# A decoder block with 32 experts: each expert's token load takes 96 rows in place of 128

**Profiler page.** How to read it: one execution, slowest core, us unless ns; L and a number is a source line. 1 busy time by engine, 2 the same in 40 slices (tenths; PEclk the granted TensorE clock), 3 DMA queues, 4 the chain that set the end, 5 groups by cost and what they waited for, 6 DMA issues and landing times.

```text
span 1778.4 us, 35422 instructions
## 1 busy us (share of the span) xinstructions
PE 1670.4 (94%) x14793; PEld 930.9 (52%) x14793; DVE 1012.6 (57%) x2453; ACT 442.4 (25%) x1072; POOL 211.8 (12%) x311
## 2 busy tenths in 40 slices
PE   5999999999999999999999999987999999999990
PEld 3455444544444545555455545545777775555550
DVE  2486526555555354443544435555778877776754
ACT  5120324333444212222122121112222122122110
POOL 3030000000110222202222051010000000000003
PEclk9999999999999999999999999988999999999995
DMA  9377218001211110101101176489899999999997
GB/s 350 120 265 252 71 71 263 25 24 32 63 48 52 47 33 16 33 21 31 34 16 33 56 292 232 148 284 370 330 425 427 426 427 426 429 427 427 429 422 303
DMA packets 109014, 363.70 MB, mean 205 GB/s; under 512 B 12890, under 2 KB 56840, under 8 KB 96428
## 3 DMA queue, kind: packets, MB, share of 16 engines
q1 hardware_dynamic: 86256, 282.70, 41.0%
q10 hardware_dynamic: 15708, 54.73, 8.4%
q0 software_dynamic: 6960, 25.04, 3.8%
HBM read 316.42 MB, written 58.74 MB: 211 GB/s over the span
## 4 chain that ended last, share of the span: by engine, by line
PE 80%; DMA 14%; DVE 3%; POOL 1%; issue 1%; ACT 1%; SPq 1%; ACTq 0%; POOLq 0%; DVEq 0%
PE bank L298 78%; DMA arena<-in_w_e_out 11%; DMA arena<-in_w_in 1%; POOL arena L759 1%; PE bank L945 1%; DMA arena<-y_slots,ints 1%; SPq L380 1%; DVE arena L2396 0%; DVE arena L1887 0%; PE bank L1233 0%; ACTq L1397 0%; DMA arena<-in_kn_g_c 0%; DVE arena L2386 0%; ACT arena L1523 0%; DMA x_slots<-arena,ints 0%
## 5 line engine op out<-in xcount | busy, mean ns | idle before, releaser
L298 PE MATMUL bank<-arena 128*32 128x256 f32 (+7 forms) x14414 | 1627.4, 388 | 36.4 <-DMA arena<-in_w_e_in 7.1
L298 PEld LDWEIGHTS bank<-arena 128*32 128x32 f32 (+3 forms) x14414 | 884.7, 131 | 748.5 <-issue 548.1
L2386 DVE STREAM_TRANSPOSE arena<-arena 32x256 f32<-32x256 f32 x372 | 161.9, 435 | 5.7
L2396 DVE STREAM_TRANSPOSE arena<-arena 32x128 f32<-32x128 f32 x384 | 157.5, 410 | 4.8
L1725 ACT ACTIVATE arena<-bank 128x128 f32<-128x128 f32 x96 | 19.7, 278 | 395.4 <-PE bank L298 395.4
L1717 ACT ACTIVATE arena<-arena 128x96 f32<-128x96 f32 x248 | 92.1, 460 | 5.2 <-DVE arena L2386 5.2
L2377 DVE TENSOR_TENSOR arena<-bank,arena 128x512 f32<-128x512 f32 x64 | 35.5, 557 | 99.9 <-PE bank L298 99.8
L2144 DVE TENSOR_TENSOR arena<-arena,bank 128x128 f32<-128x128 f32 (+1 forms) x40 | 11.4, 286 | 130.3 <-PE bank L298 130.3
L759 POOL DMA_INDIRECT arena<-y_slots,ints x16 | 17.1, 1070 | 542.9 <-DMA y_slots<-arena 537.9
L684 POOL TENSOR_TENSOR arena<-arena 64x256 f32<-64x256 f32 x96 | 70.2, 731 | 30.3 <-DVE arena L2120 23.7
L1887 DVE RECIPROCAL arena<-arena 128x512 f32<-128x512 f32 x10 | 33.5, 3349 | 30.8 <-ACT arena L1452 30.8
(11 more groups left out here) (337 smaller groups left out, 1030.1 us busy)
## 6 DMA issues: line engine op xcount, KB each, us to landing
arena<-in_w_e_in SPq DMA_DIRECT2D x64, 2048.0 KB, 24.4
arena<-in_w_e_out SPq DMA_DIRECT2D x32, 2048.0 KB, 25.2
arena<-in_w_ada SPq DMA_DIRECT2D x12, 2048.0 KB, 12.4
arena<-in_w_in SPq DMA_DIRECT2D x32, 512.0 KB, 3.8
arena<-x_slots ACTq DMA_DIRECT2D x32, 512.0 KB, 10.3
y_slots<-arena ACTq DMA_DIRECT2D x32, 288.0 KB, 9.3
y_slots<-arena POOLq DMA_DIRECT2D x21, 384.0 KB, 17.2
arena<-in_w_in SPq DMA_DIRECT2D x3, 2048.0 KB, 21.3
```

Of the source, the lines that this page charges most:

```text
L298: return nc.tensor.matmul(o, l, r, start=start, stop=stop)
L2386: ins = V.transpose(e_xT[s][ts(b, QT), :, ts(t, QT)], rows[:, :, b, :])
L2396: ins = V.transpose(hT[ts(q, QT), :, ts(t, QT)], e_h[ts(c, QT), r, :].rearrange("p (n k) -> p k n", k=4))
```

**Timings so far.**

| | before |
|---|---|
| median of 3 runs | 1779.69 us (1779.67 to 1782.38) |
| span of the profiled execution | 1778.4 us |
| PE busy | 1670.4 us (94%) |
| DVE busy | 1012.6 us (57%) |
| ACT busy | 442.4 us (25%) |
| DMA moved in the whole span | 363.70 MB, mean 205 GB/s |
| experts' phase, first matmul to last | 1212.0 to 1736.2 us |
| 1300 to 1700 us: PE busy | 387.1 of 400 us |
| 1300 to 1700 us: DMA engines | share 1.01, 427 to 428 GB/s |

**Task.**

```python
# D_MODEL = 1024, SEQ = 1024, N_EXPERTS = 32, TOP_K = 2, D_EXPERT = 512
# each token goes to 2 experts; a block of slots holds the tokens of one expert
xb = x[slot_tok].reshape(n_blocks, MOE_BLOCK, D)

def expert_block(args):
    xs, e = args
    gate, up = jnp.split(xs @ w_e_in[e], 2, axis=-1)       # w_e_in[e]: 1024 x 1024
    return (jax.nn.silu(gate) * up) @ w_e_out[e]           # w_e_out[e]: 512 x 1024

yb = lax.map(expert_block, (xb, block_exp)).reshape(n_slots, D)
y = jnp.zeros((NT, D), f32).at[slot_tok].add(yb.astype(f32) * slot_w[:, None])
```

**Patch.** The load of an expert's token rows takes CAP = 96 rows into the first 96 partitions of the buffer. Before, it took P = 128 rows into all 128 partitions. The first row, the order of the instructions, the semaphores and every other transfer are the same.

```diff
@@ -1697,7 +1697,7 @@
             act.wait_ge(sem("router_dve"), COUNTS)
 
             def load_x(e, s):
-                act.dma_start(e_xs[s], xslot_d[ds(CAP * e, P)]).then_inc(sem(f"xs{s}_in"), 16)
+                act.dma_start(e_xs[s][0:CAP], xslot_d[ds(CAP * e, CAP)]).then_inc(sem(f"xs{s}_in"), 16)
 
             for s in range(2):
                 act.wait_ge(sem(f"x_sc{s}"), 16 * NT)
```

**Effect.** Slower: a run takes 1.6% more time than it did.

| | before | after |
|---|---|---|
| median, same chip | 1781.04 us | 1811.07 us (1809.68 to 1811.79) |
| ratio | | 1.0159, 95% interval 1.0146 to 1.0171 |
| span of the profiled execution | 1778.4 us | 1809.2 us |
| an expert where transfers set the pace | 16.87 us | 17.95 us |
| 1400 to 1500 us | 427 GB/s | 391 GB/s |

The kernel moves 4.2 MB less and takes 30.0 us more. In the profiled executions the first expert load is issued at 1208.88 us in place of 1205.39, 3.5 us later in a part that the change does not reach, so the medians and not the spans give the size.

The account below looks back on a forecast made before the run. Transfers were taken to bound the late expert phase, with PE close behind. 25 loads x 0.307 = 7.7 us, plus 0.3 us for the first load, gave 8.0 us: 1779.7 - 8.0 = 1771.7 us, range 1769.0 to 1776.0.

Parts of the forecast that it names:

- What bounds the kernel: Late expert phase, 1487.61 to 1690.10 us: transfers set the time at 16.87 us an expert, over PE's 15.59.
- What the bytes are worth: Token loads in the expert loop: each 0.131 MB smaller, 0.307 us at 427 GB/s, 7.7 us for 25 loads.
- That the rate stays at 427 GB/s: Late expert phase: smaller loads priced at the old 427 GB/s, so an expert should take 16.56 us.
- That bytes saved before about 1285 us buy nothing: Until about 1285 us DMA engines run at 347 GB/s, share 0.91; bytes saved there only widen the gaps.
- The rival that was named: Token loads: 96 rows on 12 of 16 DMA engines, eight each, time stays 1779.7 us; within 0.2% given 0.12.

**Why the prediction was wrong.**

**What bounds the kernel: right.** It was said that transfers set the pace late in the expert phase, at 16.87 us an expert and 427 GB/s, with PE close behind at 15.59. After the change transfers set it still more: the chain that ended last runs through the weight transfers from 1365 us on, not from 1460, and PE's instructions need the same 15.6 us an expert where nothing holds them up.

**What the bytes are worth: right.** It was said that 0.131 MB less per load save 0.307 us at 427 GB/s, 7.7 us for 25 loads, and an expert of 16.56 us. With the same 384 KB a load, but spread over all 128 partitions as 768 columns (a quarter of each token left out), an expert took 16.58 us and the kernel 1774.5 us against 1783.6, which is 9.1 us less with an interval of 5.5 to 12.8.

**That the rate stays at 427 GB/s: the step that failed.** The forecast divided the remaining bytes by the old rate. After the change the rate was 391 GB/s from 1400 to 1500 us with the DMA engines fully busy (share 1.01), and fell to 316 GB/s while a load of 96 rows ran. An expert took 17.95 us, not the 16.56 of the forecast, and the kernel 1811.1 us against 1781.0. Its weights and stores, 6.68 MB, are 15.65 us at 427 GB/s, so the smaller load costs 2.30 us where the larger one cost 1.22.

**The main cause.** While a load of 96 rows runs, the packets that are written into SBUF take longer, its own and those of the weights. The reason, as two comparisons with other loads show, is how a load's rows are dealt out to the 16 DMA engines, not how many bytes they have. After the change, packets of 16 KB of weights that overlapped a packet of this load took 786 ns on average from 1300 to 1500 us, all others 613. Over 1400 to 1600 us that made 661 ns where it was 613, with 24.4% of them over 700 ns where there were none but one. The stores, which read 96 rows out of SBUF, kept their 122 ns.

Two comparisons change the dealing out and leave bytes and partitions alone. With source rows given as 16 groups of 8, and all 128 partitions and all 512 KB as before the change, the kernel took 1838.4 us; with single rows from nearly the same stretch of DRAM it took 1783.1, and the kernel before 1783.6. With 64 rows written to the same partitions, in 8 groups of four rows (on 8 engines) the kernel took 1786.3 us, and as single rows (on 16 engines) 1802.0, where the kernel before took 1782.3. In this pair the weight packets beside the load took 615 and 812 ns from 1300 to 1500 us.

Two things are not shown. The 96 rows themselves were never dealt out in another way; that this is what the change suffers from rests on these comparisons, and on bytes and source having been excluded. And no row shows which engine writes which partitions. That engines hold one another up where they write the same group of partitions is the likeliest mechanism; it is inferred from the stores' being spared and from the source stretch having no part in it. It doesn't explain all: the kernel with 8 groups of four fell to 405 GB/s after 1500 us.

The Trainium skill, DMA: Bandwidth & Descriptors, section The descriptor swizzle, states that in a 128-partition transfer each DMA engine writes the eight partitions of one SBUF port, two sets of four that lie 32 apart. By that rule engines that take six neighbouring rows of the 96, or 8 neighbouring rows, reach across ports, and 4 neighbouring rows among the first 64 partitions don't. The runs agree in order: 245 GB/s with groups of 8 alone on the queues, 305 for 96 rows, 377 for 128, and until 1500 us no slower weight packets beside groups of 4. The 405 GB/s that followed are against it. The Trainium skill, SBUF — State Buffer, section Door 1: The DMA port swizzle, adds that partitions 0 to 63 reach only 8 of the 16 ports; that alone can't be the cause, as the slowest kernel, the one with groups of 8, wrote all 128 partitions evenly.

**The stretch of DRAM that is read has no part.** Reading the 96-row stretch into 128 partitions left the time at 1783.1 us against 1783.6; reading every second row from another place into 96 partitions took 1811.6 us.

**That bytes saved before about 1285 us buy nothing: moot.** It was said that the engines aren't full until then. They are still not full at every moment, but the slack is smaller: from 1240 to 1285 us (the mean of three windows of 15 us) their share is 0.91 where it was 0.86, while they move 330 GB/s in place of 334. The chain passes to the transfers over 95 us earlier.

**The rival that was named: wrong too, though it looked at the right thing.** It put the 96 rows on 12 of the 16 engines with no gain, 1779.7 us. The load does use 16: from 1400 to 1500 us the kernel after has 540 small packets for 5.5 experts, 98 each; with 16 engines for every transfer there should be 96, and with 12 for this load 92. What counted was how the rows are dealt out to them. A slower kernel was given 2 chances in 100, since nothing in the sum let packets of other transfers change.

**What to carry to other kernels.**

Price a transfer by the rate that it leaves to the others, and not by its own bytes alone: before making a load smaller by cutting partitions, see whether a load that runs beside it fills the DMA engines. Where it does, measure the rate beside the smaller load before trusting the sum. Rows that are read for nothing can be worth their bytes: here 96 partitions x 1024 columns lost 30.0 us, where the same bytes as 128 partitions x 768 columns gained 9.1 (in a kernel that leaves out columns it needs, so not a way out here). A share of busy DMA engines near 1 with a lower rate than elsewhere means slower packets, and the rate in windows of a few microseconds says beside which transfer.

**What the runs showed of the hardware.**

- The shape of a load's source alone changes the speed of every transfer beside it: 427 against 394 GB/s from 1400 to 1500 us for 64 rows in the same partitions, in 8 groups of 4 or singly; 405 against 394 from 1500 to 1600 us.
- Token loads of one kind hold themselves up as well, with nothing else on the queues: 377 GB/s into 128 partitions, 305 into 96, 245 into 128 with the source in groups of 8.
- The number of engines that take part changes with the source's shape: the count of small packets fits 8 engines for 8 groups of 4 rows, and 16 for 32 single rows (97 and 115 an expert).
- Stores of 96 rows beside the same weight stream aren't slowed, 121 to 123 ns for 3072 bytes in all kernels, and the weights keep their 613 ns a packet in the kernel before, which has these stores too.
- The slowing is confined to the load's own time: after the change weight packets took 786 ns beside it and 613 elsewhere (1300 to 1500 us).
